# The first feed-forward norm's per-token factor applied behind the up projection, on GpSimd

**Profile.** How to read it: one execution, slowest core, us unless ns; L and a number is a source line. 1 busy time by engine, 2 the same in 40 slices (tenths; PEclk the granted TensorE clock), 3 DMA queues, 4 the chain that set the end, 5 groups by cost and what they waited for, 6 DMA issues and landing times.

```text
span 490.5 us, 7668 instructions; the slowest of 8 cores (487.1 to 490.5 us)
## 1 busy us (share of the span) xinstructions
PE 460.9 (94%) x2847; PEld 377.7 (77%) x2847; DVE 347.6 (71%) x619; ACT 322.1 (66%) x537; POOL 18.7 (4%) x40
## 2 busy tenths in 40 slices
PE   6899999999999896899999999999998899999994
PEld 5786788888788896799999999999787455555431
DVE  2856661324846876999999998777796679887312
ACT  4938944313479725888888886556686699886322
POOL 4001110000203000000000000000000000000000
PEclk8799999999999997999999999999999999999998
DMA  7996032222320498999655565899997474999930
GB/s 186 339 290 213 0 126 90 87 86 82 103 76 20 130 318 306 301 349 309 222 157 157 160 173 146 262 310 340 329 332 259 167 237 144 336 312 340 344 138 21
DMA packets 30870, 101.71 MB, mean 207 GB/s; under 512 B 3489, under 2 KB 4658, under 8 KB 30834
## 3 DMA queue, kind: packets, MB, share of 16 engines
q1 hardware_dynamic: 30466, 100.37, 63.8%
q10 hardware_dynamic: 368, 0.87, 0.6%
HBM read 100.96 MB, written 0.26 MB: 206 GB/s over the span
## 4 chain that ended last, share of the span: by engine, by line
PE 75%; DVE 11%; ACT 6%; issue 4%; DMA 2%; POOL 1%; SPq 0%; DVEq 0%; POOLq 0%; ACTq 0%
PE ps L1317 22%; PE ps L1310 10%; PE ps L1319 10%; PE ps L1312 10%; PE ps L1311 10%; DVE w_lo L966 4%; PE ps L1699 4%; PE ps L1554 3%; DMA xv<-xT 2%; ACT w_hi L660 2%; POOL sbG L637 1%; DVE rinv L988 1%; PE ps L1395 1%; PE ps L1461 1%; PE ps L1671 1%
## 5 line engine op out<-in xcount | busy, mean ns | idle before, releaser
L966 DVE TENSOR_TENSOR w_lo<-w_raw,w_hi 128x1024 fp32r<-128x1024 f32 (+2 forms) x160 | 180.2, 1154 | 52.7 <-ACT w_hi L660 52.4
L660 ACT ACTIVATE w_hi<-w_raw 128x1024 fp32r<-128x1024 f32 (+2 forms) x160 | 155.2, 997 | 42.7 <-PE ps L1312 37.2
L1317 PE MATMUL ps<-h_parts,w_hi 128*128 128x388 f32 x336 | 98.6, 364 | 2.0 <-DVE us L1137 1.2
L1319 PE MATMUL ps<-h_parts,w_lo 128*128 128x194 f32 x336 | 85.2, 254 | 0.0
L1317 PEld LDWEIGHTS ps<-h_parts,w_hi 128*128 128x128 f32 x336 | 63.4, 189 | 2.7 <-DVE us L1137 1.4
L1319 PEld LDWEIGHTS ps<-h_parts,w_lo 128*128 128x128 f32 x336 | 64.3, 191 | 0.0
L1317 PE MATMUL ps<-y,w_hi 128*128 128x384 f32 x176 | 50.5, 361 | 0.0
L1319 PE MATMUL ps<-y,w_lo 128*128 128x192 f32 x176 | 44.0, 250 | 0.0
L1310 PE MATMUL ps<-h_hi,w_hi 128*128 128x194 f32 (+1 forms) x112 | 38.4, 343 | 4.5 <-DVE w_lo L1015 2.8
L1310 PE MATMUL ps<-w_hi,h_parts 128*66 128x512 f32 (+1 forms) x102 | 41.8, 410 | 0.0
L1311 PE MATMUL ps<-w_lo,h_parts 128*66 128x512 f32 (+1 forms) x102 | 38.5, 377 | 0.0
(11 more groups left out here) (249 smaller groups left out, 776.8 us busy)
## 6 DMA issues: line engine op xcount, KB each, us to landing
w_raw<-w_up SPq DMA_DIRECT2D x88, 512.0 KB, 8.5
w_raw<-w_mix SPq DMA_DIRECT2D x51, 512.0 KB, 7.8
w_raw<-w_down SPq DMA_DIRECT2D x22, 512.0 KB, 7.9
w_raw<-w_down SPq DMA_DIRECT2D x16, 384.0 KB, 3.5
w_raw<-w_down SPq DMA_DIRECT2D x16, 320.0 KB, 3.1
xv<-xT SPq DMA_DIRECT2D x3, 512.0 KB, 11.3
w_raw<-w_mix SPq DMA_DIRECT2D x4, 256.0 KB, 8.3
x<-xT SPq DMA_DIRECT2D x2, 388.0 KB, 11.6
```

The lines of the kernel that those rows point to most:

```text
L660: s.activation(w_hi[split_slot(u)][:, 0:cols], w_raw[raw_slot(u)][:, 0:cols], ACT.Copy).then_inc(w_hi_ready, 1)
L966: v.tensor_tensor(w_lo[split_slot(u)][:, 0:cols], w_raw[raw_slot(u)][:, 0:cols], w_hi[split_slot(u)][:, 0:cols].bitcast(F32), ALU.subtract ...
L1317: mm(ps[:, bank, 0:2 * n], w[0], hi_lo.rearrange("p a t -> p (a t)"), start=first, stop=False, skip_group_check=True)
L1319: return mm(ps[:, bank, 0:n], w[1], hi_lo[:, 0, :], start=False, stop=last, skip_group_check=True)
```

**Old kernel.**

| | before |
|---|---|
| time, median of 3 runs | 492.42 us (492.32 to 493.12) |
| the profiled execution, its time | 492.96 us |
| its span, slowest core | 490.5 us |
| spans of the 8 cores | 487.1 to 490.5 us |
| busy: TensorE | 460.9 us (94%) |
| busy: VectorE | 347.6 us (71%) |
| busy: ScalarE | 322.1 us (66%) |
| busy: GpSimd | 18.7 us (4%) |

**Task.**

```python
def rms_norm(x, g):
    xf = x.astype(jnp.float32)
    y = xf * lax.rsqrt(jnp.mean(xf * xf, axis=-1, keepdims=True) + EPS)
    return (y * g.astype(jnp.float32)).astype(x.dtype)

def conv_ffn(h, w_up, conv_w, conv_b, w_down):
    T = h.shape[1]
    u = h @ w_up                                   # 1024 -> 5632
    up = jnp.pad(u, ((0, 0), (CONV_WIDTH - 1, 0), (0, 0)))
    c = conv_b + sum(up[:, i:i + T] * conv_w[i] for i in range(CONV_WIDTH))   # width 3
    g, val = jnp.split(c, 2, axis=-1)
    return (jax.nn.gelu(g) * val) @ w_down         # 2816 -> 1024

# layer 0, behind the mixer
x = x + mixer_gla_sb(...)
h = rms_norm(x, norm_ffn[0])
x = x + conv_ffn(h, ffn_w_up[0], ffn_conv_w[0], ffn_conv_b[0], ffn_w_down[0])
```

**Change tried.**

`xn` goes away. `h_hi` and `h_lo` are now the halves of x times gain, made block by block as `x` is updated, and the reciprocal of the root is multiplied into `us`, after the up projection, by one GpSimd instruction per pair (128x2x194; the last pair's by VectorE). Pair 0 is split like the others. Three units of the up projection are split among the blocks of the output projection. TensorE runs blocks 0 to 6 of units 0 and 1, then their last block, then the sum of squares, then the rest. Taps, gelu and product of a pair are done in the step of the next pair.

```diff
-WHOLE_PAIRS = (0,)
-WHOLE = ([U_UP0 + 2 * i + k for i in WHOLE_PAIRS for k in range(2)] + [U_UP1 + GT * i + GT - 1 for i in range(2, NG)]
+WHOLE = ([U_UP1 + GT * i + GT - 1 for i in range(2, NG)]
...
+        UP0_EARLY = {3: U_UP0 + 0, 4: U_UP0 + 1, 6: U_UP0 + 2}
+        UP0_LATER = range(U_UP0 + len(UP0_EARLY), U_UP0 + AHEAD)
...
         # GpSimd
+            for i in range(FC - 1):
+                pool.wait_ge(rinv_ready, 2)
+                pool.wait_ge(u_summed, i + 1)
+                two = us[i % 2][:, :, :]
+                g.tensor_tensor(two, two, rinv[:, 0:WIN0].unsqueeze(1).broadcast_to([P, 2, WIN0]), ALU.mult).then_inc(u_scaled, 1)
...
         # ScalarE
             for c in range(KC):
                 act.wait_ge(x_updated, c + 1)
+                gained_hi(1, c)
                 square_block(1, c, x[:, c, NORM_X[1]])
-            for u in BEFORE_NORM1:
+                if c in UP0_EARLY:
+                    hi(UP0_EARLY[c])
+            for u in UP0_LATER[0:2]:
                 hi(u)
             roots(1)
-            for c in range(KC):
-                act.wait_ge(xn_ready, c + 1)
-                s.activation(h_hi[:, c, :], xn[:, c, :], ACT.Copy).then_inc(hi_ready, 1)
             s.activation(warm[:, :], eps_col[:, :], ACT.Gelu_apprx_tanh)
-            for u in AFTER_NORM1:
+            for u in UP0_LATER[2:3]:
                 hi(u)
...
             def mid(i):
-                act.wait_ge(u_summed, i + 1)
+                act.wait_ge(u_scaled, i + 1)
...
-            for i in range(FC):
+            up_low(0)
+            for u in UP0_LATER[3:]:
+                hi(u)
+            hi(U_UP0 + AHEAD)
+            hi(U_UP0 + AHEAD + 1)
+            for i in range(1, FC):
+                mid(i - 1)
+                up_low(i)
                 hi(U_UP0 + 2 * i + AHEAD)
-                up_low(i)
-                if i:
-                    gelu(i - 1)
+                gelu(i - 1)
                 hi(U_UP0 + 2 * i + AHEAD + 1)
-                mid(i)
-                if i:
-                    y_hi_part(i - 1)
+                y_hi_part(i - 1)
+            mid(FC - 1)
             gelu(FC - 1)
             y_hi_part(FC - 1)
...
         # VectorE, in the output projection's blocks
                 if c >= 2:
                     add_square(1, c - 1)
+                if c:
+                    h_lo_part(1, c - 1)
+                if c - 1 in UP0_EARLY:
+                    lo(UP0_EARLY[c - 1])
+            h_lo_part(1, KC - 1)
             add_square(1, KC - 1)
-            for u in BEFORE_NORM1:
+            for u in UP0_LATER[0:2]:
                 lo(u)
             inverses(1)
...
-            for c in range(KC):
-                v.scalar_tensor_tensor(xn[:, c, :], x[:, c, :], gain_at(1, c), rinv[:, 0:WIN0], ALU.mult,
-                                       ALU.mult).then_inc(xn_ready, 1)
-                if c:
-                    norm1_lo(c - 1)
-            norm1_lo(KC - 1)
-            for u in AFTER_NORM1:
+            for u in UP0_LATER[2:3]:
                 lo(u)
...
-            for i in range(FC):
+            up_sum(0)
+            for u in UP0_LATER[3:]:
+                lo(u)
+            lo(U_UP0 + AHEAD)
+            lo(U_UP0 + AHEAD + 1)
+            for i in range(1, FC):
+                conv(i - 1, 1, 0)
+                conv(i - 1, 1, 1)
+                conv(i - 1, 2, 0)
+                up_sum(i)
+                conv(i - 1, 2, 1)
                 lo(U_UP0 + 2 * i + AHEAD)
-                up_sum(i)
+                product(i - 1)
                 lo(U_UP0 + 2 * i + AHEAD + 1)
-                if i:
-                    product(i - 1)
-                conv(i)
-                if i:
-                    y_lo_part(i - 1)
+                y_lo_part(i - 1)
+            last = us[(FC - 1) % 2][:, :, :]
+            dve.wait_ge(u_summed, FC)
+            v.tensor_tensor(last, last, rinv[:, 0:WIN0].unsqueeze(1).broadcast_to([P, 2, WIN0]), ALU.mult).then_inc(u_scaled, 1)
+            for back in (1, 2):
+                for k in range(2):
+                    conv(FC - 1, back, k)
             product(FC - 1)
             y_lo_part(FC - 1)
...
         # TensorE
+            for m in range(2):
+                up0_blocks(m, range(7))
+            for m in range(2):
+                up0_blocks(m, range(7, KC))
+            for m in range(2, UP):
+                if m == 2:
+                    sum_squares(1)
+                up0_blocks(m, range(KC))
```

More of the change, by code:

```diff
@@ L263, in trunk @@
         f0 = ExitStack()
-        xn = sb("xn", [P, KC, WIN0], F32, f0)
         u_lo = [sb(f"u_lo{k}", [P, 2, WIN0], F32, f0) for k in range(2)]
@@ L353, in trunk @@
         consts = sem("consts")
-        xn_ready = sem("xn_ready")
+        u_scaled = sem("u_scaled")
         hi_ready = sem("hi_ready")
@@ L502, in trunk @@
         OUT0_SPLITS = {0: (U_S, U_S + 1), 2: (U_S + 2,), 4: (U_S + 3,)}
-        BEFORE_NORM1 = range(U_UP0, U_UP0 + 2)
-        AFTER_NORM1 = range(U_UP0 + 2, U_UP0 + AHEAD)
+        UP0_EARLY = {3: U_UP0 + 0, 4: U_UP0 + 1, 6: U_UP0 + 2}
+        UP0_LATER = range(U_UP0 + len(UP0_EARLY), U_UP0 + AHEAD)
         SPLIT = [u for u in range(U_END) if u not in WHOLE]
@@ L791, in up_low @@
                 act.wait_ge(unit_done, U_UP0 + 2 * i + 2)
-                if i in WHOLE_PAIRS:
-                    if i:
[L795 to L799, removed]
                 if i >= 2:
@@ L1108, in _ @@
                     add_square(1, c - 1)
+                if c:
[3 more added lines that the diff above has]
+            h_lo_part(1, KC - 1)
             add_square(1, KC - 1)
-            for u in BEFORE_NORM1:
+            for u in UP0_LATER[0:2]:
                 lo(u)
             inverses(1)
[L1113 to L1117, removed]
-            for c in range(KC):
-                v.scalar_tensor_tensor(xn[:, c, :], x[:, c, :], gain_at(1, c), rinv[:, 0:WIN0], ALU.mult,
-                                       ALU.mult).then_inc(xn_ready, 1)
-                if c:
-                    norm1_lo(c - 1)
-            norm1_lo(KC - 1)
-            for u in AFTER_NORM1:
+            for u in UP0_LATER[2:3]:
                 lo(u)
             def up_sum(i):
-                if i in WHOLE_PAIRS:
-                    return
-                dve.wait_ge(u_half, sum(k not in WHOLE_PAIRS for k in range(i + 1)))
+                dve.wait_ge(u_half, i + 1)
                 if i:
@@ L1137, in up_sum, with conv @@
                 v.tensor_tensor(us[i % 2][:, :, :], ps[:, pair_banks(i), 0:WIN0], u_lo[i % 2][:, :, :], ALU.add).then_inc(u_summed, 1)
[L1139 to L1149, removed]
+            def conv(i, back, k):
+                if back == 1:
+                    dve.wait_ge(u_mid, 2 * i + k + 1)
+                else:
+                    dve.wait_ge(conv1, 2 * i + k + 1)
+                acc = cv[i % 2][:, k, :]
+                v.scalar_tensor_tensor(acc, us[i % 2][:, k, HALO - back:WIN0 - back], tap(0, 2 * i + k, 2 - back), acc,
+                                       ALU.mult, ALU.add).then_inc(conv1 if back == 1 else conv2, 1)
             def product(i):
@@ L1510, in _, with up0_blocks @@
                 out0(c, order).then_inc(unit_done, 1)
-            for m in range(UP):
-                u = U_UP0 + m
-                if m == 0:
-                    sum_squares(1)
[L1517 to L1532, removed]
+            def up0_blocks(m, blocks):
+                if blocks[0] == 0:
+                    if m >= 4:
+                        pe.wait_ge(u_summed, m // 2 - 1)
+                    pe.wait_ge(w_lo_ready, splits_to(U_UP0 + m))
+                for c in blocks:
+                    if m < 2:
+                        pe.wait_ge(lo_ready, KC + c + 1)
+                    ins = both(m % 4, w_parts(U_UP0 + m, c), h_parts[:, c, :, :], c == 0, c == KC - 1)
+                if blocks[-1] == KC - 1:
+                    ins.then_inc(unit_done, 1)
+            for m in range(2):
[4 more added lines that the diff above has]
+                if m == 2:
+                    sum_squares(1)
+                up0_blocks(m, range(KC))
             for c in range(KC):
```

**Predicted.** The prediction took TensorE to bound the up projection from 208.3 us on, with VectorE hardly less full. Gain 13 - 2 - 2.5 = 8.5 us gave 483.9 us, range 479.5 to 490.5.

**Outcome.** The edit cost 4.6% of the run time.

| | before | after |
|---|---|---|
| time, median | 492.41 us | 515.45 us |
| ratio (95% interval) | | 1.0456 (1.0431 to 1.048) |
| its span, slowest core | 490.5 us | 512.9 us |
| busy: GpSimd | 18.7 us | 80.6 us |

The change makes the kernel 23 us slower. On the page after, one group is new, and GpSimd stands third in the chain that ended last, where it had 1% before.

What follows compares the result with a forecast made beforehand.

Steps and rivals of the forecast that it cites:

- The new order and the early start: Up projection: pair 0 starts right behind the output projection, not waiting for square sum, root and reciprocal; pairs 0 and 1 end near 194.2 us.
- The size of that gain: Up projection: TensorE stands some 13 us earlier than before, after about 1 us of new wait before pair 3.
- in about 2 us would just fit: Up projection: GpSimd's multiply of 388 columns, reading SBUF beside a full VectorE, in about 2 us just fits a pair's order.
- 0.1 to 0.2 us more of VectorE per pair: Up projection: VectorE's added time beside GpSimd's multiply, costing 2 to 3 us over 20 pairs.
- The slower side: Multiply takes about 4 us, ScalarE and VectorE wait, 20 pairs each grow 0.8 us or more: about 498 us; chance 0.10.
- 2 us of wait in the first down unit: Start of down projection: last pair's scaling, taps, gelu and product come after the pair before, an estimated 2 us wait.

**Why the prediction was wrong.**

The prediction was 483.9 us (479.5 to 490.5); the kernel took 515.45 us, against 492.41 before. The main cause: GpSimd's multiply of 388 columns and VectorE's splits, products and taps hardly run beside each other (the multiply takes 3.79 us in place of 0.99, or a split 1.97 us in place of 1.22), and VectorE had no room. With the multiply left out and all else of the change kept, the kernel took 486.27 us; so the multiply costs 29 us.

- **The new order and the early start: right in kind.** I forecast that TensorE would start the up projection without waiting for the square sum, root and reciprocal. It does: from 184.4 to 189.3 us it is now busy for 4.90 us, where it was for 0.86, at a granted clock of 1.00 in place of 0.68.
- **The size of that gain: off.** I put it at 13 us, because I took TensorE to have done pairs 0 and 1 at 208.3 us. The stretch from 197.0 to 208.3 us held 64 matmuls, and a pair has 32, so pair 2 was done as well; less one pair's 4.64 us the gain is 8.4 us. Measured without the multiply: the stage from the output projection to the down projection takes 105.4 us in place of 113.4, 8.0 us less, and the whole kernel 7 us less.
- **The multiply "in about 2 us would just fit": the step that failed.** It takes 0.99 us when it goes first and 3.79 us when VectorE's two splits (each takes a weight unit's low part), a product and a subtraction go first. In the second case it ends 0.80 us after VectorE's last instruction. VectorE then waits for ScalarE's tap, the tap for the multiply, and TensorE for the sums. On core 0 TensorE's wait for sums is 18.2 us. From a pair's sum to the next it is 5.35 us where the multiply goes first and 6.21 us where it goes last, against 4.59 us without the multiply, so it fits in neither order. With VectorE made to wait until each multiply was done, the multiply took 0.99 us again and the kernel 508.26 us, 7.2 us less than the change: an added wait made it faster. A multiply slow by itself would have made it some 50 us slower (an estimate: 4.6 + 3.8 = 8.4 us a pair in place of 5.82, over 20 pairs).
- **"0.1 to 0.2 us more of VectorE per pair": mis-sized.** (Over 20 pairs that is 2 to 4 us; the sum took 2.5.) With the multiply on a tile of its own, for which no engine waits, a VectorE tap beside it reads up to 989 ns in place of 405, the pace goes from 4.59 to 5.15 us a pair, and the kernel takes 499.25 us. So 13 us go without any wait for the result, 0.56 us a pair. The change, in which the taps wait for the multiply, takes 16 us more; there VectorE's idle time before its taps is 17.7 us on core 0. TensorE needs 4.64 us a pair and VectorE 4.59, so all but 0.05 us of what VectorE loses shows in the time.
- **The trace of before had it.** There, two masks of 128 columns on GpSimd took 1.52 us in one place and 2.63 us in another. I read the ratio as a slowdown by a factor and scaled it by columns. But both ended just behind a scan of VectorE's that ran beside them: at 154.21 us where the scan ended at 153.87, and at 159.66 us where it ended at 159.57. That fits a wait until VectorE was through, which does not grow with the mask's columns; no run tested it on the masks themselves. The Trainium skill's page "SBUF — State Buffer" has the rule in the section "Who interferes with whom": "A DVE instruction with two SBUF inputs contends with a GpSimd instruction that reads SBUF". The trace after the change agrees: the splits, products and subtractions have two SBUF inputs, and beside them the multiply reads 3.79 us in place of 0.99. The two scans, core 0 before:

```profile
151.85 2.02 DVE L1048 TENSOR_TENSOR_SCAN sbA<-sbA,sbR 128x896 f32<-128x896 f32 x1 [4.07 <-ACT sbA L727]
...
157.46 2.11 DVE L1048 TENSOR_TENSOR_SCAN sbA<-sbA,sbR 128x896 f32<-128x896 f32 x1
```

- **The slower side: the right wait, with a size that is luck, and a price too small.** I named a multiply of about 4 us, for which ScalarE and VectorE wait, with 0.8 us more a pair, 498 us. They do wait. But the 4 us came from scaling a mask's time by its columns, so that 10 of 21 multiplies took 3.79 or 3.80 us is a coincidence, and 8 others took 0.99 or 1.00 us. The pace came to 5.82 us, 1.2 us more than the 4.59 without the multiply.
- **2 us of wait in the first down unit: too low.** TensorE's matmuls waited 5.9 us there for `y`. After that idle time the granted clock read 0.50 for 6 us, and 19 matmuls ran where 44 did before. The down projection takes 59.8 us in place of 50.2. Without the multiply no such wait is left: 50.5 us.

Not shown is why the multiply, which starts 0.10 us ahead of the split both times, goes first in some pairs and last in others.

**What to carry to other kernels.**

An engine that looks idle is no free place for work if it and the full engine hold each other up, as GpSimd and VectorE did here: ask what the full engine runs beside the moved work, and look in the trace for the same engine's instructions at two lengths. Where one instruction shows two times, subtract the neighbour's work from the longer one before scaling either by size: 3.79 us less the 2.89 us that VectorE worked beside it leaves 0.90, near the 0.99 of the short one. When two engines run level (here 4.64 and 4.59 us a pair), there is no slack in which a half microsecond can hide, on whichever engine it is put: on VectorE the multiply cost 0.47 us a pair, on GpSimd 0.56 to 1.23.

**What the runs showed of the hardware that was not expected.**

- GpSimd was held through four VectorE instructions in a row, not one: a multiply that began at 245.24 us ended at 249.03, with VectorE at work from 245.34 to 248.23. It had 0.10 us ahead of that and 0.80 us behind it, so of its 0.99 us hardly 0.1 was done in the 2.89 us between. Where the splits beside it were shorter, 128x640 at 0.81 us in place of 1.22, the multiply took 3.00 us: 3.79 less 2 x 0.41 is 2.97. It ended at 305.54, 0.82 us after the last of the four (304.72).

```profile
302.54 3.00 POOL L642 TENSOR_TENSOR us<-us,rinv 128x388 f32<-128x388 f32 x1 [3.82 <-DVE us L1128]
302.64 0.81 DVE L966 TENSOR_TENSOR w_lo<-w_raw,w_hi 128x640 fp32r<-128x640 f32 x1
...
303.64 0.81 DVE L966 TENSOR_TENSOR w_lo<-w_raw,w_hi 128x640 fp32r<-128x640 f32 x1
...
304.38 0.34 DVE L1148 TENSOR_TENSOR y<-cv,y 128x192 fp32r<-128x192 f32 x1
```

- It goes the other way as well: where the multiply got in first it kept 0.99 us, and the split beside it grew from 1.22 to 1.97 us, by 0.75 us. With the multiply on a tile of its own it held a tap in place of a split: 0.99 us in place of 0.41.
